# The last MLP's down projection by seven block products for 20 of 24 inner tiles, and the modulation dealt out anew

## The diff under test

In layer 3 the first eight inner tiles stay plain. The other 24 become a second block of the interleaved kind: eight up jobs, five groups of seven-product pairs (20 inner tiles) between the other up jobs, and a plain down projection of the last four inner tiles. All seven-product code takes the layer as a parameter; in layer 3 a product has 256 columns. The split weights of the pairs 0 and 1 of a group lie in two places of their own (WX), the pairs 2 and 3 in the up jobs' place (WHU), and the pairs 0, 1 and 2 are prepared while the up jobs ahead of them run. In layer 2 the products stay, and only the dealing out of the 48 modulation slabs over the up jobs differs.

```diff
-S_GROUPS = 7
+S_GROUPS = {2: 7, 3: 5}
...
-for _t, _n in zip(range(2, 32), (1, 2, 2, 1, 2, 2) + (1,) * 6 + (2,) * 14 + (0, 1, 1, 2)):
+for _t, _n in zip(range(2, 32), (2, 2, 1, 1, 1, 1) + (1, 1, 2, 1) + (1, 1, 1, 2) + (2,) * 12 + (0, 2, 2, 2)):
...
-    mlp(3, 56, h, False)
+    add("mlp_up", KT, 3, "u", 56, group=0)
+    add("down", KT, 3, "h", h, group=0, last=False, gate=5)
+    add("s_mlp", len(seven_product_jobs(S_GROUPS[3])), 3, "u", 56, gate=5)
+    add("down", KT, 3, "h", h + KT, nk=4, group=S_GROUPS[3], last=True, gate=5)
...
+        WX = [(at("WXH0", [7, 2, P], A_CT, F32R), at("WXL0", [7, 2, P], A_ADA, F32R)),
+              (at("WXH1", [7, 2, P], A_B + 28 * KB, F32R), at("WXL1", [7, 2, P], A_B + 35 * KB, F32R))]
...
+        def units(blk, q, low, *at):
+            if blk.ctx or q % 4 >= 2:
+                return (WLU if low else WHU)[(slice(None), blk.pair_slot(q)) + at]
+            return WX[q % 4][low][(slice(None),) + at]
...
                 def pair_hi(q):
                     g, d = divmod(q, 4)
-                    j, slot = down_job(q), pair_slot(q)
-                    if d >= 2:
+                    j = blk.down_job(q)
+                    if not blk.ctx and d < 2:
+                        act.wait_ge(S("pe_job"), (blk.down_job(q - 4) if g else blk.up_job(4)) + 1)
+                    elif not blk.ctx and g == blk.groups - 1:
+                        act.wait_ge(S("pe_job"), (blk.up_job(blk.plain + 1) if d == 3 else blk.down_job(blk.plain - 5)) + 1)
+                    elif not blk.ctx:
+                        act.wait_ge(S("pe_job"), blk.up_job(4 * g + 1 + 2 * d) + 1)
+                    elif d >= 2:
                         act.wait_ge(S("pe_job"), j - 1)
...
                     for k in range(2):
-                        for m, (w, x) in enumerate(((WHU, HCh), (WHU, HCl), (WLU, HCh))):
-                            mm = pe.matmul(s_bank(q, role), w[:, slot, unit, k], x[:, comb, k], ...)
+                        for m, (w, x) in enumerate(((0, HCh[blk.layer]), (0, HCl[blk.layer]), (1, HCh[blk.layer]))):
+                            mm = pe.matmul(s_bank(blk, q, role), units(blk, q, w, unit, k), x[:, comb, k], ...)
...
                     if kind == "down":
                         for name, e in S_ORDER[:-1]:
                             read(4 * g + e, name)
-                        if d < 2:
+                        if blk.ctx and d < 2:
                             weights(n + 2)
+                        if not blk.ctx and d == 0:
+                            weights(n + 3)
...
-                    if n == 28:
+                    if n == blk.plain:
                         tile_low(g, 0)
                         combined_low(g, 0)
                         combined(g, 1)
                         tile_low(g, 1)
                         combined_low(g, 1)
                         weights(4 * g)
+                        if not blk.ctx:
+                            weights(4 * g + 1)
```

More of the change, by code:

```diff
@@ L37 @@
 FT = FF // P
-MLP_GROUPS = 4
 ALPHA = 4.0 ** 0.25
@@ L123, with __init__, again, up_job @@
 }
-def again(name, n):
-    return SEEN[name][1] + n
+class SevenProducts:
+    def __init__(self, layer, j0):
+        self.layer, self.j0, self.ctx = layer, j0, layer == 2
+        self.groups = S_GROUPS[layer]
+        self.jobs = seven_product_jobs(self.groups)
+        self.up = {t: n for n, (kind, t) in enumerate(self.jobs) if kind == "up"}
+        self.down = {q: n for n, (kind, q) in enumerate(self.jobs) if kind == "down"}
+        self.half = (TC if self.ctx else T) // 2
+        self.plain = 4 * self.groups
+        self.end = j0 + len(self.jobs)
+        self.before = 0 if layer == 2 else S_GROUPS[2]
+    def again(self, name, n):
+        per = {"s_prod": 24, "s_read": 28, "s_raw_hi": 4, "s_raw_lo": 4, "s_weights": 4, "s_hidden": 4, "s_plain_hi": 0}.get(name, 2)
+        more = 4 if self.before and name in ("s_hidden", "s_plain_hi") else 0
+        return SEEN[name][1] + self.before * per + more + n
+    def up_job(self, t):
+        return self.j0 + self.up[t]
+    def down_job(self, q):
+        return self.j0 + self.down[q]
+    def pair_slot(self, q):
+        return (q + (q // 4 == self.groups - 1)) % 2
 S_ADA = {}
-for _t, _n in zip(range(2, 32), (1, 2, 2, 1, 2, 2) + (1,) * 6 + (2,) * 14 + (0, 1, 1, 2)):
+for _t, _n in zip(range(2, 32), (2, 2, 1, 1, 1, 1) + (1, 1, 2, 1) + (1, 1, 1, 2) + (2,) * 12 + (0, 2, 2, 2)):
     S_ADA[_t] = tuple(range(144 + sum(map(len, S_ADA.values())), 144 + sum(map(len, S_ADA.values())) + _n))
@@ L174, in plan @@
     add("res2", 8, 2, "o", 16, ctx=True, gate=2)
[L176 to L183, removed]
+    add("s_mlp", len(seven_product_jobs(S_GROUPS[2])), 2, "u", 40, ctx=True, gate=5)
     adas.append(NADA)
-    add("down", KT, 2, "h", h, nk=4, ctx=True, group=S_GROUPS, last=True, gate=5)
+    add("down", KT, 2, "h", h, nk=4, ctx=True, group=S_GROUPS[2], last=True, gate=5)
     h += 4
@@ L548, in build @@
         for p in PHASES:
-            if p["kind"] in ("res", "res2", "s_mlp") or (p["kind"] == "down" and p["group"] == 0):
+            if p["kind"] in ("res", "res2") or first(p, "s_mlp", 2) or (p["kind"] == "down" and p["group"] == 0):
                 gates += 1
@@ L582, in ln_slots, with hidden_ready, s_bank, s_up_banks @@
             return list(enumerate(LN_TILES[idx][u], n))
-        S_J0 = next(p["j0"] for p in PHASES if p["kind"] == "s_mlp")
-        S_END = S_J0 + len(S_JOBS)
+        SEVEN = {p["layer"]: SevenProducts(p["layer"], p["j0"]) for p in PHASES if p["kind"] == "s_mlp"}
         def tiles_of(j):
[L589 to L597, removed]
+            return 4 if any(b.end <= j < b.end + KT for b in SEVEN.values()) else KT
         def raw_landed(engine, j):
             engine.wait_ge(S(f"raw_land{j % 2}"), j // 2 * 16 + 16)
[L603 to L613, removed]
+        def hidden_ready(engine, blk, t):
+            engine.wait_ge(S("s_hidden"), blk.again("s_hidden", t + 1))
+        def s_bank(blk, q, role):
+            return BANK[((7, 0, 1), (4, 5, 6))[q % 2][role]][:, 0:blk.half]
+        def units(blk, q, low, *at):
+            if blk.ctx or q % 4 >= 2:
+                return (WLU if low else WHU)[(slice(None), blk.pair_slot(q)) + at]
+            return WX[q % 4][low][(slice(None),) + at]
+        def s_up_banks(blk, t):
+            if blk.ctx:
+                return PAIR[t % 2][:, P:P + T], PAIR[t % 2][:, P + T:P + TC]
+            return BANK[2 + t % 2][:, 0:T], None
         D_J0 = next(p["j0"] for p in PHASES if p["kind"] == "qkd")
@@ L883, in _ @@
                 elif p["kind"] == "s_mlp":
-                    s_mlp_pool()
+                    s_mlp_pool(SEVEN[p["layer"]])
                 elif p["n"] > 4 + 4 * behind_ln:
@@ L1413, in last_hi @@
-                    act.wait_ge(S("pe_job"), (down_job(27) if u < 2 else up_job(30)) + 1)
+                    j = blk.end + u
+                    act.wait_ge(S("pe_job"), (blk.down_job(blk.plain - 1) if u < 2 else blk.up_job(blk.plain + 2)) + 1)
                     raw_landed(act, j)
@@ L1423, in relu @@
                     g, u = divmod(t, 4)
-                    if t < 2:
-                        act.wait_ge(S("bank_read"), S_J0 + 2)
+                    early = blk.ctx and t < 2
+                    if not blk.ctx and t == 0:
+                        act.wait_ge(S("down_read"), 1)
+                    if early:
+                        act.wait_ge(S("bank_read"), blk.j0 + 2)
                     else:
-                        act.wait_ge(S("pe_job"), up_job(t) + 1)
+                        act.wait_ge(S("pe_job"), blk.up_job(t) + 1)
@@ L1435, in relu @@
                         act.sem_inc(S("early_done"), 1)
                     else:
-                        act.sem_inc(S("bank_read"), 5 if t >= 8 and S_JOBS[S_UP[t] - 1][0] == "down" else 1)
-                    act.activation(HF[:, u], HF[:, u], ACT.Square).then_inc(S("s_hidden"), 1)
-                for kind, n in S_JOBS:
+                        act.sem_inc(S("bank_read"), 5 if t >= 8 and blk.jobs[blk.up[t] - 1][0] == "down" else 1)
+                    act.activation(HF[:, u, 0:2 * blk.half], HF[:, u, 0:2 * blk.half], ACT.Square).then_inc(S("s_hidden"), 1)
@@ L1441, in s_mlp_act @@
+                for kind, n in blk.jobs:
                     if kind == "down":
-                        if n % 4 < 3:
+                        if not blk.ctx and n % 4 < 3:
+                            if n % 4 == 0:
+                                pair_hi(n + 3)
+                        elif n % 4 < 3:
                             pair_hi(n + 1)
-                        elif n == 27:
-                            up_hi(30)
-                            up_hi(31)
+                        elif n == blk.plain - 1:
+                            up_hi(blk.plain + 2)
+                            up_hi(blk.plain + 3)
@@ L1451, in s_mlp_act @@
                     g, u = n // 4 - 1, n % 4
+                    if blk.ctx and n < 4:
```

(107 more changed lines are left out.)

226 lines of the change are left out of this document (118 added, 108 removed).

## The computation

```python
def _mlp(h, w1, w2):
    return jnp.square(jax.nn.relu(h @ w1)) @ w2
...
for i in range(DEPTH):            # second block, DEPTH = 2; layers 2 and 3 of the kernel
    last = i == DEPTH - 1
    # the modulation: six vectors from a matrix of 1024 x 6144
    sx1, cx1, gx1, sx2, cx2, gx2 = jnp.split((cond_x @ ada_w[i] + ada_b[i])[:, None, :], N_MOD, axis=-1)
    ...
    x = x + gx2 * _mlp(_modulate(_rms(x, norm_mlp_g[i]), sx2, cx2), mlp_w1[i], mlp_w2[i])
    if not last:
        ctx = ctx + gc2 * _mlp(_modulate(_rms(ctx, norm_mlp_g[i]), sc2, cc2), mlp_w1[i], mlp_w2[i])
```

## Where the time went without the edit

| what | value |
|---|---|
| time, median of 3 | 2770.09 us (2769.64 to 2770.70) |
| profiled execution: its time, its span | 2769.9 us, 2768.1 us |
| TensorE matmul busy | 2716.1 us, 98% |
| TensorE weight load busy | 2329.8 us, 84% |
| VectorE / ScalarE / GpSimd busy | 62% / 40% / 42% |
| mean granted TensorE clock | 0.998 |

### One profiled run, no edit

How to read it: one execution, slowest core, us unless ns; L and a number is a source line. 1 busy time by engine, 2 the same in 40 slices (tenths; PEclk the granted TensorE clock), 3 DMA queues, 4 the chain that set the end, 5 groups by cost and what they waited for, 6 DMA issues and landing times. The chain is left out here.

```text
span 2768.1 us, 37521 instructions
## 1 busy us (share of the span) xinstructions
PE 2716.1 (98%) x13862; PEld 2329.8 (84%) x13862; DVE 1724.7 (62%) x2721; ACT 1119.5 (40%) x1795; POOL 1174.9 (42%) x589
## 2 busy tenths in 40 slices
PE   7999999999999999999999989999999999999999
PEld 5877788888777788887999989999998877888887
DVE  7757577865465589996424688888863577432111
ACT  4334533334465533334223533333343348433222
POOL 3542654445522644445322444434445233344443
PEclk9999999999999999999999999999999999999999
DMA  7450255542521255543111333344222131223222
GB/s 284 157 201 24 91 191 190 196 175 95 178 69 53 89 191 189 197 169 104 60 62 57 117 104 104 125 142 137 77 77 77 61 103 59 67 94 99 91 99 91
DMA packets 92578, 328.43 MB, mean 119 GB/s; under 512 B 10373, under 2 KB 11141, under 8 KB 92297
## 3 DMA queue, kind: packets, MB, share of 16 engines
q1 hardware_dynamic: 81216, 287.04, 30.0%
q10 hardware_dynamic: 11208, 39.33, 4.2%
HBM read 322.67 MB, written 2.10 MB: 117 GB/s over the span
## 5 line engine op out<-in xcount | busy, mean ns | idle before, releaser
L746 POOL TENSOR_TENSOR WL<-RAW,WH 128x1024 fp32r<-128x1024 f32 (+1 forms) x364 | 897.9, 2469 | 1222.2 <-ACT WH L1063 687.5
L1138 ACT ACTIVATE WH<-RAW 128x1024 fp32r<-128x1024 f32 x164 | 172.6, 1053 | 206.3 <-PE pair L2050 151.4
L1063 ACT ACTIVATE WH<-RAW 128x1024 fp32r<-128x1024 f32 (+1 forms) x169 | 175.8, 1042 | 126.3 <-DMA RAW<-in_wst 63.9
L2612 DVE SCALAR_TENSOR_TENSOR XT<-pair,GATE,XT 128x512 f32 (+1 forms) x92 | 69.0, 750 | 226.4 <-PE pair L2050 192.0
L2431 DVE CUSTOM_DVE_ANT_0 ADA<-ADA,CB 128x1024 f32<-128x1024 f32 x80 | 145.9, 1827 | 94.6 <-DMA ADA<-in_ast 92.3
L2050 PE MATMUL pair<-Hh,WH 128*128 128x512 f32 x432 | 168.5, 390 | 2.2 <-DVE Hl L905 2.2
L2050 PE MATMUL pair<-Hl,WH 128*128 128x512 f32 x432 | 168.1, 389 | 0.0
L2050 PE MATMUL bank<-U1l,WH 128*128 128x512 f32 x432 | 168.1, 389 | 0.0
L2050 PE MATMUL bank<-U1h,WH 128*128 128x512 f32 x432 | 168.1, 389 | 0.0
L2050 PE MATMUL pair<-Hh,WL 128*128 128x512 f32 x432 | 168.1, 389 | 0.0
L2050 PE MATMUL bank<-U1h,WL 128*128 128x512 f32 x432 | 168.0, 389 | 0.0
(11 more groups left out here) (539 smaller groups left out, 7256.5 us busy)
## 6 DMA issues: line engine op xcount, KB each, us to landing
RAW<-in_wst SPq DMA_DIRECT2D x386, 512.0 KB, 3.3
ADA<-in_ast SPq DMA_DIRECT2D x144, 512.0 KB, 4.6
ADA<-in_ast ACTq DMA_DIRECT2D x48, 512.0 KB, 3.9
NB<-in_nbias ACTq DMA_DIRECT2D x8, 768.0 KB, 4.4
XT<-in_xt SPq DMA_DIRECT2D x8, 256.0 KB, 12.9
STRIP<-in_strip ACTq DMA_DIRECT2D x8, 256.0 KB, 2.7
CB<-in_cb ACTq DMA_DIRECT2D x4, 512.0 KB, 4.4
RAW<-in_wst SPq DMA_DIRECT2D x8, 256.0 KB, 2.6
```

The source lines that it names most:

```text
L746: pool.tensor_tensor(WL[:, s4, 0:nk], RAW[:, s2, 0:nk], WH[:, s4, 0:nk].bitcast(F32), ALU.subtract)\
L1063: act.activation(WH[:, u, 0:nk], RAW[:, u % 2, 0:nk], ACT.Copy).then_inc(S("hi_done"), 1)
L1138: act.activation(WH[:, c % 4], RAW[:, c % 2], ACT.Copy).then_inc(S("hi_done"), 1)
L2612: ins = dve.scalar_tensor_tensor(out=flat(XT[:, ds(jl, 1)]), in0=bank[:], scalar=gate_of(jl), in1=flat(XT[:, ds(jl, 1)]), op0=ALU.mult, op ...
```

## Forecast, written ahead of the run

The prediction took TensorE to bound both MLPs. Layer 3's matmul saving (-7.9 us), layer 2's gain (-7.2) and charged standing and late reads (+4) summed to -11.1 us: 2759 us, between 2752 and 2767.

## Measured

The kernel now needs 1.1% more time.

| kernel | median | runs |
|---|---|---|
| before | 2769.86 us | 2768.95 to 2770.70 |
| changed | 2801.02 us | 2798.87 to 2802.39 |

The changed kernel is slower by 31 us: the ratio is 1.0112, with a 95% interval of 1.0099 to 1.0124.

The account below looks back on a forecast made before the run.

Parts of the forecast that it names:

- the charge for waits in the new block: Layer 3 and layer 2's end: 3 us of standing at the last group, 1 us for moved slabs and late reads.
- gains of 7.9 us from fewer matmul columns in layer 3: Layer 3, 20 pairs: 24 matmuls of 512 columns (5.44 us) become 42 of 256 (5.05 us), saving 7.9 us in all.
- 7.2 us from the new dealing in layer 2: Layer 2: 4.9 us less wait at the first group plus 2.3 us back from the clock.
- The 3 us: Layer 3's last group: standing charged because its preparation has only two up jobs, 10.9 us, ahead of it.
- a chain put at 14 us: Layer 3's last group: hidden sums, weight sums and splitting of the first pair, some 14 us against 10.9 us of up jobs.
- a TensorE that is busy almost without a gap: Both MLPs: TensorE bounds them, so a matmul costs the distance to the next start.
- The 256-column matmul: Layer 3's pairs: 0.120 us each, from a line through 0.227 (512 columns) and 0.173 (384).
- The opposite outcome: Layer 3: 0.140 us matmuls lose 9 us, 8 us waits outweigh layer 2's gain: 2780 us; slower had chance 0.05.
- a saving of 0.39 us a pair: Layer 3: each of 20 pairs takes 5.05 us of matmuls instead of 5.44 us.
- Its wait: Layer 2's first group: TensorE stands 7.5 us; two slabs fewer at 2.4 us each should remove 4.9 us.
- The granted clock: Layer 2: at 0.91, 174 matmuls took 32.45 us instead of 30.1; with a short wait 2.3 us should come back.

## Looking back

### Why the prediction was wrong

**What failed: the charge for waits in the new block.** The prediction took 4 us for all standing (3 at the last of the five groups, 1 for slabs moved within layer 2 and for reads that come late in the shorter products) against gains of 7.9 us from fewer matmul columns in layer 3 and 7.2 us from the new dealing in layer 2. It looked for lateness in the preparation only in the last group. Measured by start-to-start distances, TensorE loses 43.1 us in layer 3's MLP, against 0.2 us before. About 20 us are products that wait for VectorE to read an earlier one, 8 us the first products of the second to the fifth group, 4.5 us the five returns from the products to the up jobs, and about 6 us are some 65 matmuls that ran 0.21 us apart instead of 0.12 after such a stop. The last group, which had been charged 3 us, lost about 10 us at its first two stops alone (4.75 and 5.2). The 3 us came from a chain put at 14 us, for which no row was given, against 10.9 us of up jobs: that chain took 16.5 us, from the start of the first of the two up jobs (2715.2) to the first product (2731.7). The second stop was not on its path at all: VectorE, in order, stood 5.8 us for the third pair's weights to be loaded before it read the first product.

**The main cause.** The main cause is GpSimd's work on the pairs' weights (it forms their low parts). With that work left out but for 8 of 128 columns, the kernel took 2776.4 us instead of 2801.0, 24.6 of the 34 us that layer 3's seven-product block costs (2801.0 less the 2766.7 of the new dealing alone). It acts, in part at least, by holding up VectorE's instructions with two SBUF inputs: 39 of them in the block lasted 65 us longer than their shortest, a sum of 0.42 us up to 2.6 us, and each ended 0.28 or 0.29 us after an instruction of GpSimd. 42 of the 65 us fell to GpSimd's work on the pairs; the other 23 us fell to its work on the up jobs, and they stayed when the pairs' work was left out, in a kernel that lost only 17.1 us of standing. With VectorE's weight sums cut to 8 of 128 columns and GpSimd's work kept, it took 2788.3 us: sums that need 0.16 us were held up for as long as 2.35. With GpSimd's instructions for the pairs cut into pieces of 256 columns it took 2801.0 us: VectorE lost 49 us instead of 65, but GpSimd needed 115 us instead of 88.

**Why the block of the layer before stands it.** Its products of 384 columns make a group last 4 x 42 x 0.173 + 4 x 48 x 0.173 = 62.3 us; with 256 and 512 columns a group has 4 x 42 x 0.120 + 4 x 24 x 0.2265 = 41.9 us. What scales with weights did not shrink: a pair still has about 4.4 us of GpSimd and 1.7 us of sums, an up job 2.5 us of GpSimd. The prediction started from a TensorE that is busy almost without a gap, and put no load of GpSimd or VectorE beside the shorter groups. Their busy shares before (42% and 62%) leave room, each by itself; added as one resource, for the stretch where they work, they don't. The change puts three of four preparations into the 21.7 us of the up jobs, with 14.5 us of GpSimd and 12.0 us of two-input VectorE work. With two ahead instead of three, and all work the same, the kernel took 2793.9 us, 7.1 us less. The layer before comes close to its cadence, with 63.0 to 63.8 us for each of its second to fifth groups, though its VectorE is stretched too (some 55 us over its whole block). That the holds find slack there fits these numbers; no run tested it.

**The wait that the trace names is not the cause.** Four of the stops, 8 us, are at a group's first product and end with a wait for an up job's bank in PSUM. Without that wait the kernel took 2804.1 us: the standing moved to the next products.

**What was right.** The 256-column matmul was put at 0.120 us from a line through 0.227 (512 columns) and 0.173 (384); it measured 0.12. The opposite outcome had been put down to 0.140 us for such a matmul, held there by weight loads, and 8 us of waits; the matmul part did not come, and the standing alone (43.1 us) was five times those 8 us. The saving of 7.9 us of matmul time is there: the excess of 43.1 us less 7.9 makes the 35 us by which layer 3 is longer. But a saving of 0.39 us a pair leaves only 1.6 us a group for any wait, and even with almost no GpSimd work in the pairs a group lasted 43.6 us, against 43.5 us for as much plain work (192 matmuls at 0.2265).

**The layer before: right in kind, too large.** The prediction said 7.2 us; the new dealing alone gives 3.9 us (2766.7 against 2770.6). Its wait fell from 7.53 to 2.9 us, 4.6 us less where 4.9 had been forecast. The granted clock in that stretch rose from 0.91 to 1.00 with the dealing alone. In the two traces the block itself is 6 us shorter, but the new one enters it 0.9 us later (its first product comes at 1606.5 instead of 1605.5). That delay is there at 1405 us already, in a stage that the dealing leaves alone, so the dealing doesn't explain it; what is lost beyond it was not followed up. In the changed kernel the clock was 0.96 there.

**What stays open.** The share of the hold itself, against GpSimd's own time and the places of loaded weights (RAW) that it frees late, wasn't separated: leaving out GpSimd's work takes away all three. In the chain of waits of a group, a 3.4 us weight transfer that starts when GpSimd lets go of its RAW place stands beside the sums, and in the last group VectorE stood 5.8 us for one. With the pairs' GpSimd work left out the last group still lost 5.4 us at its first two stops. A version in which VectorE's sums read one SBUF input only would tell them apart; it wasn't tried.

### What to carry to other kernels

Before trading matmuls for preparation, add up the preparation per stretch, not per kernel, and count GpSimd's time and VectorE's two-SBUF-input time as one resource. Here their sum was 26.5 us in a stretch where TensorE needs 21.7 us, and the saving turned into waits. Preparation of weights doesn't shrink with the number of columns, so a scheme that runs with little standing at 768 columns can lose at 512. A wait that the trace names last is worth removing only if nothing else was due just behind it. And compare the saving with the room it leaves: here 1.6 us a group, less than one long hold (2.2 us).

### What the runs showed of the hardware

- The hold doesn't depend on the size of the held instruction: sums of 16 elements a partition, 0.16 us free, lasted 1.3 us at the median for the first of the four sums of a pair, and up to 2.35 us.
- Cutting the holder into pieces gained nothing: a piece of 256 columns took at least 0.72 us on GpSimd, where a whole instruction of 1024 took 2.34, and 48 of the 80 sums were then held, by up to 0.57 us each, where 24 had been.
- VectorE's reads with one PSUM and one SBUF input (0.47 to 0.49 us, 140 of 140) were never held.
- Where VectorE's instruction had begun before GpSimd's, it was GpSimd's that lasted longer (2.67 instead of 2.41 us).
- TensorE kept 0.120 us a matmul with 256 columns and 128 new weight columns each time. After the 2.84 us wait at 2641.8 to 2644.6 us the granted clock was 0.5 for 3.4 us (1.2 GHz, the lower of its two levels, instead of 2.4), and its matmuls came 0.21 us apart. After a wait of the same length one group later (to 2694.4 us) they came 0.12 us apart at once, so the wait's length alone doesn't tell whether the clock falls.
